# Earlier casts of the DFT table, one moving operand for own and context tokens, own keys on ScalarE and own decays ahead of the last state

### What does this kernel compute?

```python
xl = _layernorm(x + pos[None], ln_in_g, ln_in_b)            # 2048 tokens x 1024
xc = _layernorm(ctx, ln_in_g, ln_in_b)                      # 256 context tokens
mod_l = split(silu(c) @ w_ada + b_ada, 6); mod_c = split(silu(c_ctx) @ w_ada + b_ada, 6)
# context: the final states of both directions
pc = split(_modulate(xc, mod_c[0], mod_c[1]) @ w_in + b_in, PROJ_SPLITS)
_, s_f, s_b = _hgrn_branch(pc[1], ..., s_zero, s_zero)
# latent tokens
pl = split(_modulate(xl, mod_l[0], mod_l[1]) @ w_in + b_in, PROJ_SPLITS)
ol, _, _ = _hgrn_branch(pl[1], ..., s_f, s_b)               # f = lb + (1-lb)*sigmoid(f_pre); keys are 1-f
y = sigmoid(g1) * (fourier_mix(pl[0]) @ w_fp) + sigmoid(g2) * (ol @ w_hp)
xl = _layernorm(ALPHA * xl + mod_l[2] * (y @ w_o + b_o), g, b)
h = _modulate(xl, mod_l[3], mod_l[4])
xl = _layernorm(ALPHA * xl + mod_l[5] * (square(relu(h @ w1 + b1)) @ w2 + b2), g, b)
```

### What was edited?

The two halves of each part of the DFT table are cast at tiles 6, 7 and 10, 11 in place of 8, 9 and 13, 14. The high and low parts of the three sets of tokens become views of one tile, so that the forget gates of own and context tokens are one product of 512 columns. The own keys are computed on ScalarE behind the first own strip and not on VectorE. The own decays stay on VectorE but move from strip 1 to strip 0, ahead of the last state, and the context's state is joined to the later one behind the first level. ScalarE's wait for the states moves from strip 1 to strip 4.

```diff
--- before.py
+++ after.py
@@ -45,7 +45,7 @@
 NRAW, NHI, LOOK = 5, 3, 2
 NACC, NADA = 2, 6
 DFT_AT = (5, 10)
-CAST_AT = (8, 13)
+CAST_AT = (6, 10)
 LOWS_AT = (11, 15)
 ADA_BEFORE = (0, 0, 2, 3, 5, 6, 7, 8)
 MODS_AT = 10
@@ -297,8 +297,8 @@
     psel = at_kb("psel", [T // GRID_W, NTT, P], r0 + 140)
 
     XO, XA = r0 + 64, r0 + 80
-    xh = [at_kb(f"xh{i}", [P, KD, OWN], r0 + 64 + 16 * i, F32R) for i in range(3)]
-    xl = [at_kb(f"xl{i}", [P, KD, OWN], r0 + 72 + 16 * i, F32R) for i in range(3)]
+    xs = at_kb("xs", [P, 3, 2, KD, OWN], r0 + 64, F32R)
+    xh, xl = [xs[:, i, 0] for i in range(3)], [xs[:, i, 1] for i in range(3)]
     xf = [at_kb(f"xf{i}", [P, KD, OWN], r0 + 72 + 16 * i) for i in range(3)]
     wvh, wvl = at_kb("wvh", [P, KD, BR], r0 + 8, F32R), at_kb("wvl", [P, KD, BR], r0 + 24, F32R)
 
@@ -337,7 +337,7 @@
         dft_lo z_ev z_sc z_hi z_lo u_ev u_fix g_mm g_ev four_hi four_lo t_mm t_ev x_hi x_lo f_ev v_mm v_ev kp_s
         kt_mm kt_ev s_mm s_ev mod_mm mod_ev p_ev mods01 lmax_s exp_s prep_s kx_s sc_mm pm_s climbed o_mm o_ev sq_s sq_mm ostd_s diag_s spread_mm
         o_s o_hi o_lo fo_ev y_s y_hi y_lo mv1_s std1_s z1n t2_mm t2_ev t2_odd rows_mm h_hi h_lo m1_ev m1_sq g_hi g_lo mv2_s
-        std2_s nmr2_s zn0 z2n st_out ld_small ld_prow ld_posc ld_ctx ld_xin ld_bv ld_mask ld_rows ld_rows2 ld_rows3 vstep cons cols_s sil0 st_x1""".split()
+        std2_s nmr2_s zn0 z2n st_out ld_small ld_prow ld_posc ld_ctx ld_xin ld_bv ld_mask ld_rows ld_rows2 ld_rows3 vstep cons okeys_s cols_s sil0 st_x1""".split()
     s = {n: sem(n) for n in names}
     s["ld_raw"] = [sem(f"ld_raw{i}") for i in range(NRAW + NACC + NADA)]
     s["ld_dft"] = [sem(f"ld_dft{i}") for i in range(2)]
@@ -526,9 +526,8 @@
                 if n >= 2:
                     pe.wait_ge(s["f_ev"], n - 1)
                 pe.wait_ge(s["x_lo"], 2 * 2)
-                for b in range(2):
-                    for k in range(KD):
-                        last = mm3(bank[2 + n % 2][:, b * 256:b * 256 + 256], wk[k], x_cols(b, k), k == 0, k == KD - 1)
+                for k in range(KD):
+                    last = mm3(bank[2 + n % 2][:], wk[k], (xs[:, 0:2, 0, k, :], xs[:, 0:2, 1, k, :]), k == 0, k == KD - 1)
                 last.then_inc(s["unit_mm"], 1)
 
             def f_slot(j, h, u):
@@ -848,7 +847,7 @@
                 act.wait_ge(s["unit_mm"], ring.ring[u])
                 if n == 0:
                     act.wait_ge(s["v_ev"], 2 * (NSLOT + 2))
-                elif n == 1:
+                elif n == H:
                     act.wait_ge(s["s_ev"], J_CTX + NSLOT)
                     act.wait_ge(s["st_res"], 32)
                 if n < H:
@@ -858,6 +857,13 @@
                 else:
                     dst, func, c = gates[:, n - 2 * H, :], ACT.Sigmoid, 24 + n - 2 * H
                 nc.scalar.activation(dst, bank[n % 2][:, 0:OWN], func, bias=bcol[:, c:c + 1]).then_inc(s["p_ev"], 1)
+
+            def own_keys():
+                for dr in range(2):
+                    for h in range(H):
+                        last = nc.scalar.activation(kq[:, 3 * dr, h * OWN:(h + 1) * OWN], snego[:, dr, h, :], ACT.Copy,
+                                                    scale=oml[:, dr, h:h + 1])
+                last.then_inc(s["okeys_s"], 1)
 
             def hidden(n, u):
                 r = mr[n % 4]
@@ -956,6 +962,8 @@
                 elif kind == "strip":
                     n = a[0]
                     strip_out(n, u)
+                    if n == 0:
+                        own_keys()
                     if n > LEVEL0 and (n - LEVEL0) % 2 and (n - LEVEL0) // 2 < len(LEVELS):
                         copy_keys((n - LEVEL0) // 2)
                 elif kind == "mix":
@@ -1198,9 +1206,11 @@
                         heads(lambda h, c: nc.vector.tensor_scalar(e[:, c], e[:, c], etot[:, h:h + 1], None, ALU.mult))
                         heads(lambda h, c: nc.vector.scalar_tensor_tensor(e[:, c], S[:, c], ewt[:, h:h + 1], e[:, c], ALU.mult, ALU.add))
                 dve.sem_inc(s["s_ev"], 1)
-                if job == J_CTX + NSLOT - 1:
-                    heads(lambda h, c: nc.vector.scalar_tensor_tensor(l[:, c], sctx[:, c], mb[:, h:h + 1], l[:, c], ALU.mult, ALU.add))
-                    dve.sem_inc(s["s_ev"], 1)
+
+            def join_context():
+                l = st[LATER]
+                heads(lambda h, c: nc.vector.scalar_tensor_tensor(l[:, c], sctx[:, c], mb[:, h:h + 1], l[:, c], ALU.mult, ALU.add))
+                dve.sem_inc(s["s_ev"], 1)
 
             def accumulate(u):
                 n, k = ring.nth[u], ring.nth[u] % KD
@@ -1234,10 +1244,10 @@
                     for h in range(H):
                         c = slice(h * OWN, (h + 1) * OWN)
                         up(nc.vector.tensor_scalar(dec[:, dr, c], snego[:, dr, h, :], noml[:, dr, h:h + 1], 1.0, ALU.mult, ALU.add))
-                        up(nc.vector.tensor_scalar(kq[:, 3 * dr, c], snego[:, dr, h, :], oml[:, dr, h:h + 1], None, ALU.mult))
                 settle()
 
             def own_queries():
+                dve.wait_ge(s["okeys_s"], 1)
                 dve.wait_ge(s["p_ev"], H)
                 up(nc.vector.tensor_tensor(ks[:], kq[:, 0, :], kq[:, 3, :], ALU.add))
                 up(nc.vector.tensor_tensor(kq[:, 2, :], q[:], dec[:, EARLY, :], ALU.mult))
@@ -1443,12 +1453,15 @@
                     accumulate(u)
                 elif kind == "mod":
                     mod(a[0])
-                elif kind == "strip" and a[0] == 1:
+                elif kind == "strip" and a[0] == 0:
+                    dve.wait_ge(s["v_mm"], NT * (NSLOT + 2))
                     own_decays()
                 elif kind == "strip" and a[0] == H - 1:
                     own_queries()
                 elif kind == "level":
                     level(a[0])
+                    if a[0] < 0:
+                        join_context()
                 elif kind == "square":
                     head_factors()
                 elif kind == "spread":
```

### What did one profiled run look like?

One profiled execution on the slowest core, in us unless ns is written; L12 is line 12 of the kernel. 1 busy time (PEld: TensorE's weight loads), 2 busy tenths in 40 slices (PEclk: granted clock), 3 DMA queues, 4 the chain that ended last, 5 costly groups with the idle time before them and its releaser, 6 DMA issues. The chain is left out here.

```text
span 823.0 us, 11664 instructions; the slowest of 8 cores (795.6 to 823.0 us)
## 1 busy us (share of the span) xinstructions
PE 742.1 (90%) x4712; PEld 659.1 (80%) x4712; DVE 505.9 (61%) x677; ACT 371.7 (45%) x546; POOL 251.3 (31%) x152
## 2 busy tenths in 40 slices
PE   5809999999999999999989689999777999999993
PEld 2207798999879979997989689989656999999992
DVE  4959584326418656849976968845495654334346
ACT  1754546444224435434422345434235655655651
POOL 4461112330111122113103433534433423333322
PEclk9998888888899999999999999999897999999998
DMA  8939763546315745654512424426754666656541
GB/s 267 328 113 284 252 218 105 171 155 223 117 51 155 251 137 178 203 186 122 205 52 78 154 77 128 129 90 161 263 186 162 214 185 196 183 187 193 182 154 51
DMA packets 37684, 138.79 MB, mean 169 GB/s; under 512 B 4160, under 2 KB 4160, under 8 KB 37344
## 3 DMA queue, kind: packets, MB, share of 16 engines
q1 hardware_dynamic: 31248, 114.65, 43.7%
q0 software_dynamic: 4560, 16.79, 6.0%
q10 hardware_dynamic: 1824, 6.62, 2.9%
HBM read 129.65 MB, written 8.40 MB: 168 GB/s over the span
## 5 line engine op out<-in xcount | busy, mean ns | idle before, releaser
L1055 DVE TENSOR_TENSOR low<-raw,high 128x1024 fp32r<-128x1024 f32 x118 | 167.8, 1424 | 181.0 <-ACT high L808 179.3
L429 PE MATMUL bank<-xh,high 128*128 128x256 f32 x800 | 234.4, 293 | 4.8 <-DVE low L1055 2.3
L430 PE MATMUL bank<-xl,high 128*128 128x256 f32 x800 | 230.7, 288 | 0.0
L431 PE MATMUL bank<-xh,low 128*128 128x256 f32 x800 | 230.5, 288 | 0.0
L808 ACT CAST high<-raw 128x1024 fp32r<-128x1024 f32 x160 | 167.5, 1048 | 71.7 <-PE bank L431 44.4
L429 PEld LDWEIGHTS bank<-xh,high 128*128 128x128 f32 x800 | 159.0, 199 | 7.6 <-issue 3.0
L430 PEld LDWEIGHTS bank<-xl,high 128*128 128x128 f32 x800 | 158.9, 199 | 1.5 <-issue 0.2
L431 PEld LDWEIGHTS bank<-xh,low 128*128 128x128 f32 x800 | 158.6, 198 | 0.0
L1518 POOL TENSOR_TENSOR low<-raw,high 128x1024 fp32r<-128x1024 f32 x42 | 109.6, 2614 | 127.5 <-ACT high L808 127.5
L1522 POOL TENSOR_TENSOR xl<-xf,xh 128x1024 fp32r<-128x1024 f32 x18 | 46.8, 2597 | 185.4 <-ACT xh L835 185.4
L429 PE MATMUL bank<-wvh,xh 128*128 128x512 f32 x144 | 58.3, 405 | 0.0
(11 more groups left out here) (234 smaller groups left out, 1285.4 us busy)
## 6 DMA issues: line engine op xcount, KB each, us to landing
raw<-in_w SPq DMA_DIRECT2D x64, 512.0 KB, 3.6
raw<-in_w_ada SPq DMA_DIRECT2D x48, 512.0 KB, 5.7
raw<-in_w_later SPq DMA_DIRECT2D x20, 512.0 KB, 6.5
xt<-in_x SPq DMA_DIRECT2D x16, 512.0 KB, 15.9
raw<-in_wg SPq DMA_DIRECT2D x16, 512.0 KB, 3.5
scratch_xn<-xt POOLq DMA_DIRECT2D x14, 512.0 KB, 6.9
xin<-scratch_xn POOLq DMA_DIRECT2D x7, 1024.0 KB, 6.9
raw<-in_w_slot SPq DMA_DIRECT2D x12, 512.0 KB, 6.1
```

Source lines behind the costliest of these rows:

```text
L429: nc.tensor.matmul(out, w[0], x[0], start=first, stop=False)
L430: nc.tensor.matmul(out, w[0], x[1], start=False, stop=False)
L431: return nc.tensor.matmul(out, w[1], x[0], start=False, stop=last)
L1055: nc.vector.tensor_tensor(lo, raw[ring.slot[u]][:], hi.bitcast(F32), ALU.subtract).then_inc(s["low_vector"], 1)
```

### What were the times without the change?

| | |
|---|---|
| median of 3 runs | 844.52 us (836.05 to 870.58) |
| profiled execution | 825.03 us; span of its slowest core 823.0 us |
| TensorE busy | 742.1 us, 90% of the span |
| VectorE busy | 505.9 us, 61% |
| ScalarE busy | 371.7 us, 45% |
| GpSimd busy | 251.3 us, 31% |
| span and mean granted clock, die 0 / die 1 | 810.4 us, 0.961 / 804.5 us, 0.975 |
| granted clock, 0 to 72 us / 72 to 160 us / 160 to 216 us | 1.00 / 0.81 / 0.81 |
| TensorE busy in 160 to 216 us ("fo" steps) | 56.00 of 56 us |
| longest waits of TensorE | 22.2 us for SiLU(c) at the start, 9.2 us for the first load, 7.1 us for the first norm, 5.5 us for the own queries |

### Did it help?

New time over old: 0.9714, so faster.

The changed kernel took 821.48 us (median of 22 runs, 806.21 to 869.64) against 840.77 us for the kernel before (22 runs). The ratio is 0.9714, interval 0.9645 to 0.9784; that of the two medians is 0.977. The medians take all executions, the ratios only those in which no die was held back by a lower granted clock than the rest. So the kernel became faster by 2.2 to 2.9%. Both differences of medians are about 19 us. Forecast were 830 us and 1.8%.

The account below looks back on a forecast made before the run. The prediction took TensorE, 90% busy, to bound the kernel nearly everywhere. Savings of 6 us at the start, 1 in own and context tokens and 8 in strips and levels made 15 us, 1.8%: 830 us, range 815 to 843.

Parts of the forecast that it names:

- these three terms: Start, own and context tokens, strips and levels: savings of 6, 1 and 8 us, together 15 us or 1.8%.
- a change within 2%: Whole kernel: time within 2% of the kernel before, chance 0.59; faster by over 2% had 0.37.
- the term of 6 us: Start: casts two tiles earlier shorten VectorE's wait at tile 12, and the second pair leaves the tail; together about 6 us.
- the last casts would leave the tail: Start: the second pair of casts, 1.03 us a cast, no longer sits between the last two normalisations; counted as 1.5 us.
- the second subtraction has slack: Start: GpSimd's second subtraction for the DFT table was said to have slack; no size was given for it.
- a term of 1 us: Own and context tokens: 24 products of 512 columns replace 48 of 256 per strip; 0 to 2 us, counted as 1.
- columns alone bound the stretch: Own and context tokens: products start 0.13 us apart, 256 columns need 0.132 us at clock 0.81, so instructions do not bound.
- forecast 8 us: Strips and levels: earlier decays and keys on ScalarE ready the queries near the end of strip 5; 8 of 8.9 us.
- the 2 us that it put on the low clock behind them: Strips and levels: after TensorE's waits its granted clock falls to 0.60 for 5 us, costing about 2 us.
- The way to a slower kernel that the forecast feared: Own keys delay later strips' casts and denser stretches draw a low clock, 0.85, near 865 us; over 2% slower, chance 0.04.
- TensorE waits for no strip: Strips: ScalarE's some 3 us of copies between strips 0 and 1 are mostly covered by the two strips split ahead.

Follow-up runs that it names:

- second trace of the changed kernel: Trace of the changed kernel run again without an edit, beside its partial reversions on one chip; 792.75 us, ratio 0.9776 to the kernel before.
- first trace of the changed kernel: Traced execution of the changed kernel from the first measurement, without a further edit; 833.51 us.
- first trace of the kernel before: Trace of the kernel before, without an edit, from the profile before the change; its slowest core spanned 823.0 us.

### Why the kernel became faster, and by more than forecast

The main cause is that TensorE stands still less at two places. On one chip the kernel lost 8.1 us when only the casts of the DFT table went back to their later tiles, 7.9 us when only the own keys, decays and the join of the states went back to where they were, and 2.6 us when only the merged product was split again. They add up to 18.6 us, and the whole change was worth 17.2 us as the mean of the cores and 18.6 us as the difference of the medians (811.35 to 792.75 us). The forecast had these three terms at 15 us: 6, 8 and 1. Two of them were too small: that of the casts because it left out a second wait on GpSimd, that of the merged product because it was read at one clock only. It held a change within 2% likelier than a gain of over 2%, and the gain was 2.2 to 2.9%.

**The casts at the start: the mechanism held, the term of 6 us was too small.** The forecast said that GpSimd would start its first subtraction earlier, so that VectorE's wait of 5.41 us at tile 12 would shrink to about 1 us, and that the last casts would leave the tail. The wait became 1.07 us, and SiLU(c), which opens TensorE's products, came 5.8 to 6.1 us sooner. The step that failed is "the second subtraction has slack". It had none: with the late casts it ran from 54.02 to 58.53 us, and VectorE's first two operands for the DFT, started at 56.51 us, took 4.29 us together; with the early casts they took 2.48 us. TensorE then waited 0.47 to 0.75 us for the low part of the first operand on all eight cores, and with the early casts on none. Averaged over the cores its first DFT product came 6.7 us later, where SiLU(c) came 6.0 us later. Between the kernel before and the changed one the DFT stretch of a pair of cores became 1.7 us shorter: 0.7 us up to the first product, 0.6 us because the first products started 0.21 us apart before (1.2 GHz) and 0.12 us after (2.4 GHz), and 0.3 us at a weight load that TensorE no longer waits for. Not every core had the slow products. On a core that had them the early casts were worth 7.8 us by the end of that stretch, and as the mean of all cores 8.1 us at the end of the kernel.

**The merged product: a term of 1 us that measured 2.5 to 2.6.** The forecast read the distance of two products, 0.13 us, at a granted clock of 0.81 and concluded that columns alone bound the stretch. There this is nearly true: two products of 256 columns cost 0.267 us and one of 512 columns 0.263, which is 0.8 us over 192 pairs. But six of the eight cores of the very trace that the forecast read were granted 1.00 in this stretch, and so were all eight in the second trace of the changed kernel. There two cost 0.240 us and one 0.227: each product costs about 13 ns beyond its columns (0.120 less 256 / 2.4 GHz), and 192 of them are gone. On a core granted 1.00 in both kernels the stretch took 39.3 us in place of 41.8. Which clock the stretch is granted differs from core to core and from execution to execution: in the first trace of the changed kernel all eight cores had 0.81 in it, where only the 0.8 us can be had.

The Trainium skill's page "TensorE: Matmul & The Clock Gate", section "Wait — 56ns, not 53.3ns?", puts this fixed cost at about 2.5 ns a product at the full clock; with the operands of this kernel the trace shows 13 ns, and the measurement decides.

**The work ahead of the first level: forecast 8 us, measured 7.9.** The forecast said that keys on ScalarE and earlier decays would have the queries ready near the end of the strips, so that TensorE's waits of 1.3 and 5.5 us, and the 2 us that it put on the low clock behind them, would nearly go. TensorE had waited 1.3 us, 0.2 us and 5.5 us in this stretch while VectorE computed keys, decays and the joined state before the queries, and its products ran at a granted clock of 0.88 on average. With the part in place the stretch of a pair of cores went from 27.5 to 19.0 us: waiting 5.95 us less (7.08 to 1.13), and products 2.55 us less (20.42 to 17.87 us busy) at a granted clock of 1.00. VectorE was late not by its own work alone: three of its operations ahead of the queries took 2.50, 2.49 and 3.25 us in place of 0.34, 0.34 and 1.23 us, 6.3 us more, while GpSimd subtracted. The way to a slower kernel that the forecast feared, late casts of the strips and a lower clock, did not come in the session where both kernels' clocks are on record: the mean granted clock was 0.977 before and 0.980 after.

**What the forecast did not see there.** On some cores the gain of this part is only 4 us, since the stretch takes up to 23.4 us: seven of eight cores in the first trace of the changed kernel and one of eight in the second took over 21 us. Four operations of the last state, 0.9 us in themselves, then take 8.15 us on VectorE while GpSimd subtracts three low parts one after another, and TensorE waits 3.45 us for the queries. Where its granted clock then fell to 0.89 the stretch took 23.4 us, and where it stayed at 1.00 21.6 us. The forecast was right that TensorE waits for no strip: the own keys, 3.3 us on ScalarE, are covered there. But they hold back the cast of a later strip by about 3 us, and with it a subtraction of GpSimd (from 421.7 to 424.5 us on one pair of cores), which so falls into the last state. With keys, decays and join put back the four operations took 0.87 to 0.88 us on all eight cores. With two of those subtractions given to VectorE and the keys left on ScalarE, all four took 0.87 to 0.88 us and the stretch 18.5 to 18.6 us on all eight cores as well. Whether that is worth anything in the time stays open, as 792.60 us with the two subtractions moved and 792.75 us without can't be told apart; the cores that end last need not be those that were held.

**Where nothing was gained.** In a pair of cores with nearly equal clocks (0.974 and 0.980 over the span) the other five stretches kept their lengths within 1.4 us; one of them holds the moved join, and in the other four no code changed. Why the session of 22 executions gives 2.9% and the other one 2.2% stays open. The intervals overlap, and the medians differ by 19 us in both, but in the longer session the clocks of the kernel before are on record only for its trace, so that a part of its ratio may be a clock that differed.

### What carries over to other kernels?

A wait of the bounding engine is worth its length and, if the granted clock fell in it, what the products after it lose; here 2.55 us beside 5.95. When a GpSimd operation is called slack, look also at what VectorE runs in the same microseconds. When work moves to another engine, follow what that engine does next as well: here a cast, and through it a subtraction, came later and ran into VectorE. Read the distance of two products at every clock that the cores show, before saying that columns alone bound them.

### What did the runs show of the hardware?

A GpSimd subtraction of two SBUF tiles stops VectorE. It stopped a `tensor_scalar` of 128 x 128 from and to SBUF (0.28 us alone, up to 5.41 us), one of 128 x 256 (0.34 us alone, 2.50 us), and a `scalar_tensor_tensor` with two inputs in SBUF (2.48 us for two alone, 4.29 us). Of the last state, the `scalar_tensor_tensor` operations that read PSUM kept their 0.34 to 0.35 us at every call. The Trainium skill's page "SBUF — State Buffer", section "Who interferes with whom", says that a VectorE instruction in a two-port mode contends with GpSimd, that one with two SBUF inputs contends with a GpSimd instruction that reads SBUF, and that the one which issues first holds the shared port for its whole instruction while the other blocks. By that rule, the trace agrees: 8.15 us for the four operations, which end with GpSimd's last subtraction, and 0.87 us without it.

A product costs about 13 ns beyond its columns at a granted clock of 1.00, with 256 columns (0.120 us a start, against 0.107 us of columns) as with 512 (0.227 against 0.213). At 0.81 it is at most 2 ns (0.133 us a start for 256 columns, against 0.132; 0.263 for 512, against 0.263).

Cores of one die can be granted different clocks over the same stretch. In the first trace of the kernel before, cores 0 and 1 had 0.81 from 165 to 192 us and cores 2 and 3 had 1.00.
